# Norm factors applied behind the projections, and page tokens added up on VectorE, in a hybrid decoder step

## The chip, the cores and the metric

One NeuronCore of one Trainium2 chip. The metric is the device time of one execution, in microseconds (us). A profile records one execution on the same core.

## The reference

One inference step of a two-layer decoder trunk: 512 prompt positions and 8 sample tokens, 520 columns in all, with a model width of 2048.

The even layer is x += W_out [ gMLP(h) silu(z_a) | Pool(h) silu(z_b) ] with h = RMSNorm(x) and [u | v | z_a | p | z_b] = h W_in, 5120 columns. gMLP norms v per head of 128 channels, mixes positions by a causal 128x128 matrix per head and multiplies by u. Pool takes trailing means over 2, 4, 8 or 16 positions, minus the token, and maps them.

The odd layer is x += W_out (NSA(h) silu(z)), with a second RMSNorm and a projection to 16 query heads, three pairs of K and V with 4 heads each, gates and z. One of its three branches attends to means of K and V over blocks of 64 tokens. For the samples these means come from a paged cache: 8 samples, 16 pages each, 128 tokens per page, a K row and a V row of 512 values per token. What matters here is

```
rmsnorm(x, g) = x * rsqrt(mean(x * x) + eps) * g
h @ W_in      = the projections of both layers
means         = the K and V rows of each page, summed over 64 tokens, / 64
```

All tensors are f32.

## The kernel before

Activations stand transposed: 16 tiles `A[:, k, :]` of 128 channels by 520 columns. A matrix product of full accuracy is made of three products of a shorter format: the weights are split into a high part (`w_hi`, ScalarE, `split_hi`, L348) and a low remainder (`w_lo`, VectorE, `split_lo`, L354), and the activations into `act_hi` and `act_lo` likewise. A weight tile is 128 output columns. For each tile `main` (L360) runs over two halves of 260 columns and 16 k with three matmuls each, 96 in all. Two weight slots alternate, so the high part of tile c+1 can be cast only when tile c-1 has been multiplied. Each half of the result has its own bank, and the next tile's half waits until the bank has been read.

The start: four blocks of 128 rows of x and the 8 sample rows are loaded into two slots of `x_stage`, turned by TensorE and copied into `A` (L732 to L760). ScalarE squares the 16 tiles, VectorE adds them up, TensorE sums over the channels with a matrix of ones, ScalarE takes the root and VectorE the reciprocal, for 520 columns on all partitions (`norm_act` L647, `norm_dve` L663, `norm_pe` L686). Then VectorE scales each tile by gain and factor, ScalarE casts the high part and VectorE subtracts the low part. Only then does the first tile begin. The odd layer's norm is built in the same way behind the even output projection.

The even input projection is 4 groups (`PG`) of ten tiles in the order v, u, za, v, u, za, p, p, zb, zb (`EV`, L402). ScalarE takes the results out of the banks (`evac_act` L377, `evac_p` L1297), with SiLU for the z tiles. Behind u stands the head norm of v (`square_v`, `norm_v` L1632) on ScalarE, VectorE and GpSimd, behind za the spatial product and its gate (`add_bias`, `gate_a`), behind p the pooling chain (`pool_chain` L1663) and behind zb the pool gate (`gate_m` L1693). On VectorE the order is written out by hand: in tile c it subtracts the low part of weight tile c+1, and then does the work that belongs to tile c (L1708 to L1719).

Between these matmuls TensorE sums pages. In each of a group's first eight tiles SP loads four pages (`page_units` L495), for K and V into one buffer each (`cmp_pages`, 128 tokens on the partitions, 4 pages of 512 values). `page_sums` (L817) multiplies each page by a block matrix, 32 columns of the array per page and 512 moving columns, twice per tile: after step 11 of 32 for K and after step 27 for V (`between`, L831). After eight units ScalarE copies the sums out and writes them to memory with one transfer each for K and V (`stage_means` L1307).

The even output projection is 16 tiles; VectorE adds the residual (`out_rows` L1723). Its inputs are split into high and low parts when the even input stage is over (`split_act_act`, `split_act_dve`). Behind the odd norm come 24 tiles of K and V, 16 of queries, the gates and 16 z tiles, the latter woven into the samples' attention; then the prompt's attention and the odd output projection.

```
wait(pe, sem(f"pages_landed{kv}"), 64 * (8 * i + c) + 64)
...
def between(step):
    if c < 8 and step in (11, 27):
        page_sums(i, c, step // KT)
```

Of the kernel before, what the change touches and what calls it, by code (L numbers as in the profile page):

```python
# [59 lines left out]
def _lay_consts():  # L60
# [32 lines left out]
    bm[p, 14 + p // 64] = 1.0 / 64  # L93
# [28 lines left out]
def build(nc, I, O, xT_scr, x1_scr, szT_scr, means_scr, qT_scr, kT_scr):  # L122
    ctx = ExitStack()
    with ctx:
# [54 lines left out]
        TLP, o = at("pool_tail", o, [PAD, P])  # L179
        TLS, o = at("pool_tail_s", o, [NS, P])  # L180
        SS, o = at("v_sumsq", o, [P, 5])
        SR, o = at("v_rstd", o, [P, 5])
        FIX, o = at("pool_fix", o, [P, PAD])
# [5 lines left out]
        STR, o = at("pool_state_raw", o, [NS * PAD, AH * P])  # L189
        TRIL, o = at("tril_t", o, [P, P])  # L190
        DI8, o = at("diag8", o, [P, NS])
        PGT, o = at("cmp_pages", o, [P, 2, 4, 512])
        BM, o = at("page_blocks", o, [P, 46])

        o = E_OFF
        SQ, o = at("sq", o, [P, 2, T])
        RS, o = at("rstd", o, [P, T])
        TM, o = at("norm_tmp", o, [P, 2, T])
        SQA, o = at("sq_sum", o, [P, T])

# [21 lines left out]
        NRV, o = at("new_v", o, [1, 512])  # L222
# [7 lines left out]
        L1_OFF = o  # L230
        SC, o = at("scores", o, [P, SEQ + PAGES * P + 1])
# [128 lines left out]
        def main(pe, n, half, between=None, split=None):  # L360
# [3 lines left out]
            for b in range(2):  # L364
                wait(pe, evac[b], n + 1)
                for k in range(KT):
                    if split is not None and b == 0:
                        pe.wait_ge(sem("lo_done"), KT * split + k + 1)
                    for q, (w_, x_) in enumerate(((WH, HH), (WH, HL), (WL, HH))):
                        ins = nc.tensor.matmul(MP[:, b, 0:HALF], w_[:, slot, k, :], x_[:, k, b * HALF:(b + 1) * HALF],  # L370
                                               start=(k == 0 and q == 0), stop=(k == KT - 1 and q == 2))
# [5 lines left out]
        def evac_act(act, n, dst, func=None):  # L377

            for b in range(2):
                wait(act, mm_done, 2 * n + b + 5)  # L380
                half_ = dst[:, b * HALF:(b + 1) * HALF]
                if func is None:
                    ins = nc.scalar.copy(half_, MP[:, b, 0:HALF])  # L383
                else:
                    ins = nc.scalar.activation(half_, MP[:, b, 0:HALF], func)
                ins.then_inc(evac[b], 1)

# [92 lines left out]
        def _(sp):  # L480
# [14 lines left out]
            def page_units(i, c):  # L495

                pages = [page_at(nc.sync, "cache_cmp_kv", 32 * i + 8 * s4 + c) for s4 in range(4)]
                for kv in range(2):
                    wait(sp, sem("pages_used"), 16 * i + 2 * c + kv + 1)
                    for s4 in range(4):  # L500
                        nc.sync.dma_start(PGT[:, kv, s4], pages[s4][:, kv * 512:(kv + 1) * 512]).then_inc(
                            sem(f"pages_landed{kv}"), 16)

            sp.wait_ge(sem("table_landed"), 16)
            with sp.Fori(0, PG) as i:
                for c, (kind, e) in enumerate(EV):
                    n, half = tile_no(N_EVEN_IN, 10, i, c)
                    col = nc.sync.snap(EV_COL[kind] + (2 * i + e) * P, min_val=0, max_val=4992)
                    load_w(sp, n, half, w_even[:, :, bass.ds(col, P)])
                    if c >= 2:  # L510
                        page_units(i, c - 2)
# [53 lines left out]
            for kv in range(2):  # L565
                sp.wait_ge(sem(f"means_out{kv}"), 16 * PG + 16)
# [80 lines left out]
        def norm_act(act, r):  # L647


            for k in range(KT if r == 0 else 0):  # L650
                if k >= 2:
                    act.wait_ge(sem("norm_added"), k - 1)
                nc.scalar.activation(SQ[:, k % 2], A[:, k, :], ACT.Square).then_inc(sem("norm_sq"), 1)
            act.wait_ge(sem("norm_summed"), r + 1)
            nc.scalar.activation(two(RS[:]), X[:, 2:4, 0:HALF], ACT.Sqrt, bias=eps_t[:, 0:1],
# [1658 lines left out]
```

## Time and profile before

| What | Value |
|---|---|
| Median of 3 runs | 2226.86 us (2226.35 to 2229.04) |
| The profiled execution | 2225.52 us |
| Its span, first to last instruction | 2223.9 us |
| Mean granted TensorE clock | 0.978 |
| TensorE, matmuls | 2124.3 us busy, 96% |
| VectorE | 824.4 us busy, 37% |
| ScalarE | 738.2 us busy, 33% |
| GpSimd | 402.8 us busy, 18% |
| Read from and written to memory | 335.67 and 49.21 MB |

Times in the profile are microseconds from the start of the span. PE is TensorE, DVE VectorE, ACT ScalarE, POOL GpSimd, SP SyncE; a q behind the name is the engine's sequencer. `out<-in` names the tensors of an instruction, xN how many there are. A granted clock of 1.00 is 2.4 GHz, 0.50 is 1.2 GHz. A matmul's duration is longer than the distance to the next one, since matmuls are pipelined.

### The profile page before, as it was taken

What the parts mean: (1) busy time and instruction counts of PE and PEld (TensorE: products, weight loads), DVE (VectorE), ACT (ScalarE), POOL (GpSimd) and SP (SyncE); (2) the same over time, 40 slices, a digit from 0 to 9 for tenths busy, and PEclk for the clock granted to TensorE, in tenths of its full rate; (3) what the DMA queues carried; (4) which work ended last, traced back from release to release, by engine and by line L of the source; (5) the groups of instructions that cost most, each with busy time, mean ns of one, the idle gap of its engine ahead of it and who ended that gap; (6) DMA issues with size and microseconds to landing.
All of it is one profiled execution on the core that took longest, in us unless ns stands there. A gap on an engine that the chain in (4) does not pass through costs nothing.

```text
span 2223.9 us, 47460 instructions
## 1 busy us (share of the span) xinstructions
PE 2124.3 (96%) x17752; PEld 1885.1 (85%) x17752; DVE 824.4 (37%) x1230; ACT 738.2 (33%) x1211; POOL 402.8 (18%) x570
## 2 busy tenths in 40 slices
PE   3799999999999997999999999999999989999999
PEld 2689889898889996999999999988877755558999
DVE  4524233242243335322333332333333356775221
ACT  3322112222131223222222233455554445564221
POOL 2010101101000000542343555011222110000000
PEclk7799999999999997999999999999999999999999
DMA  7565766657724453555543335678888641113442
GB/s 242 176 204 156 238 199 196 203 164 232 221 80 140 142 178 108 153 152 174 159 148 96 112 102 161 209 254 290 277 278 296 220 126 48 48 29 103 121 137 81
DMA packets 374978, 369.88 MB, mean 166 GB/s; under 512 B 17793, under 2 KB 289354, under 8 KB 374034
## 3 DMA queue, kind: packets, MB, share of 16 engines
q1 hardware_dynamic: 338562, 287.25, 43.0%
q0 software_dynamic: 20640, 63.51, 8.6%
q10 hardware_dynamic: 15616, 16.98, 2.2%
q8 instruction: 101, 1.65, 0.3%
q14 instruction: 59, 0.48, 0.1%
HBM read 335.67 MB, written 49.21 MB: 173 GB/s over the span
## 4 chain that ended last, share of the span: by engine, by line
PE 86%; DVE 5%; DMA 3%; issue 2%; SPq 1%; ACT 1%; POOLq 0%; ACTq 0%; POOL 0%; DVEq 0%
PE main L370 57%; PE main L933 7%; PE acc L823 3%; PE aux L1141 3%; PE aux L1014 3%; PE main L1184 2%; PE aux L1027 2%; PE acc L1209 2%; PE acc L1076 1%; DMA v_ring<-cache_sel_kv 1%; PE aux L873 1%; PE acc L1058 1%; DVE act_lo L681 1%; DVE a_max L2023 1%; SPq L558 1%
## 5 line engine op out<-in xcount | busy, mean ns | idle before, releaser
L370 PE MATMUL main<-act_hi,w_hi 128*128 128x260 f32 x3584 | 1036.5, 289 | 32.6 <-DVE act_lo L681 17.1
L370 PE MATMUL main<-act_hi,w_lo 128*128 128x260 f32 x3584 | 1017.3, 284 | 0.0
L370 PE MATMUL main<-act_lo,w_hi 128*128 128x260 f32 x3584 | 1017.2, 284 | 0.0
L370 PEld LDWEIGHTS main<-act_hi,w_hi 128*128 128x128 f32 x3584 | 679.6, 190 | 98.6 <-issue 70.9
L370 PEld LDWEIGHTS main<-act_lo,w_hi 128*128 128x128 f32 x3584 | 680.9, 190 | 0.2
L370 PEld LDWEIGHTS main<-act_hi,w_lo 128*128 128x128 f32 x3584 | 680.7, 190 | 0.0
L357 DVE TENSOR_TENSOR w_lo<-w_raw,w_hi 128x2048 fp32r<-128x2048 f32 x128 | 295.6, 2310 | 287.6 <-ACT w_hi L352 283.0
L352 ACT CAST w_hi<-w_raw 128x2048 fp32r<-128x2048 f32 x128 | 243.9, 1906 | 53.4 <-issue 24.9
L933 PE MATMUL main<-act_hi,w_hi 128*128 128x260 f32 x512 | 163.4, 319 | 0.0
L933 PE MATMUL main<-act_hi,w_lo 128*128 128x260 f32 x512 | 146.0, 285 | 0.0
L933 PE MATMUL main<-act_lo,w_hi 128*128 128x260 f32 x512 | 145.7, 285 | 0.0
L1490 ACT COPY sel_k_t<-aux 128x512 f32<-128x512 f32 x160 | 92.0, 584 | 153.4 <-PE aux L1014 149.3
L383 ACT COPY head_t<-main 128x260 f32<-128x260 f32 x80 | 30.1, 376 | 332.4 <-PE main L370 330.2
L933 PEld LDWEIGHTS main<-act_hi,w_hi 128*128 128x128 f32 x512 | 97.2, 190 | 27.1 <-issue 26.9
L2255 POOL DMA_DIRECT2D v_ring<-cache_sel_kv x128 | 68.8, 538 | 280.3 <-PE acc L1076 225.7
L1014 PE MATMUL aux<-ident,k_ring 128*128 128x128 f32 x640 | 97.0, 274 | 1.9 <-DMA k_ring<-cache_sel_kv 1.9
L933 PEld LDWEIGHTS main<-act_lo,w_hi 128*128 128x128 f32 x512 | 97.7, 191 | 0.0
L933 PEld LDWEIGHTS main<-act_hi,w_lo 128*128 128x128 f32 x512 | 97.5, 190 | 0.0
L1752 DVE TENSOR_REDUCE head_ss<-head_sq 128x5 f32<-128x640 f32 x28 | 23.0, 822 | 186.3 <-ACT head_sq L1386 186.3
L1184 PE MATMUL main<-probs_t,v_static 128*128 128x512 f32 (+3 forms) x256 | 89.8, 440 | 1.8 <-ACT probs_t L1538 1.8
L1141 PE MATMUL aux<-k_t,q_cmp 128*128 128x128 f32 (+3 forms) x256 | 90.2, 439 | 0.7 <-ACTq L1517 0.7
L2205 POOL TENSOR_TENSOR head_rows<-head_rows,qk_gain 128x640 f32<-128x640 f32 x28 | 84.5, 3017 | 32.4 <-DVE head_rows L1754 32.4
(286 smaller groups left out, 2093.8 us busy)
## 6 DMA issues: line engine op xcount, KB each, us to landing
cmp_pages<-cache_cmp_kv SPq DMA_DIRECT2D x256, 256.0 KB, 3.8
w_raw<-w_in_odd SPq DMA_DIRECT2D x56, 1024.0 KB, 5.6
w_raw<-w_in_even SPq DMA_DIRECT2D x40, 1024.0 KB, 5.7
k_ring<-cache_sel_kv SPq DMA_DIRECT2D x128, 256.0 KB, 4.0
v_ring<-cache_sel_kv POOLq DMA_DIRECT2D x128, 256.0 KB, 4.9
w_raw<-w_out_even SPq DMA_DIRECT2D x16, 1024.0 KB, 6.7
win_kv_sample_out<-state_win_kv SPq DMA_DIRECT2D x8, 2044.0 KB, 10.0
w_raw<-w_out_odd SPq DMA_DIRECT2D x15, 1024.0 KB, 7.1
```

What stands on the lines that cost most here:

```text
L352: nc.scalar.copy(WH[:, slot], RAW[:, slot]).then_inc(w_hi, 1)
L357: nc.vector.tensor_tensor(WL[:, slot], RAW[:, slot], WH[:, slot].bitcast(F32), ALU.subtract).then_inc(w_split, 1)
L370: ins = nc.tensor.matmul(MP[:, b, 0:HALF], w_[:, slot, k, :], x_[:, k, b * HALF:(b + 1) * HALF], start=(k == 0 and q == 0), stop=(k == KT ...
L823: ins = nc.tensor.matmul(Y[32 * s4:32 * s4 + 32, kv, :], BM[:, 14 - 2 * c:46 - 2 * c], PGT[:, kv, s4, :], start=(c == 0), stop=(c == 7))
L933: ins = nc.tensor.matmul(MP[:, b, 0:HALF], w_[:, n % 2, k, :], x_[:, k, b * HALF:(b + 1) * HALF], start=(k == 0 and r == 0), stop=(k == KT ...
L1014: ins = nc.tensor.transpose(X[:, j % 2, h * P:(h + 1) * P], KR[:, g % 8, h * P:(h + 1) * P], ident[:])
L1027: ins = nc.tensor.matmul(X[32 * g:32 * g + 32, 2 + p % 2, 0:2 * P], QP[:, smp, g, :], SKT[:, (10 * smp + p) % 3, g, :], start=True, stop=True)
L1141: nc.tensor.matmul(X[:, w % 4, 0:(j + 1) * P], QC[:, e, j * P:(j + 1) * P], KTS[:, br, i, 0:(j + 1) * P], start=True, stop=False)
L1184: ins = nc.tensor.matmul(o_[:, m * P:SEQ], VB[:, i % 2, br, m, :], PT_[:, br, m, m * P:SEQ], start=(br == 0 and m == 0), stop=False)
L1490: nc.scalar.copy(SKT[:, g // 2 % 3, :, (j % 2) * P:(j % 2 + 1) * P], X[:, j % 2, :].rearrange("p (g t) -> p g t", g=KV)).then_inc(sem("k_e ...
L2205: pseq2.do(nc.gpsimd.tensor_tensor(kn, kn, GQ[:, gain].unsqueeze(1).to_broadcast([P, 5, P]), ALU.mult))
L2255: nc.gpsimd.dma_start(VR[:, g % 8], page[:, 512:1024]).then_inc(sem(f"v_landed{g // 2 % 4}"), 16)
```

## The change

There are five parts.

- The norm factor leaves the activations. `act_hi` and `act_lo` are split from gain times x, and the factor, one per column, is multiplied where a result leaves its bank. This is done by VectorE (`evac_scaled`) for the even input tiles, the K, V and query tiles, the gates and z. ScalarE's evacuations go; SiLU and sigmoid run on ScalarE in place, behind VectorE's evacuation of both halves.
- The sums of squares of the even norm come from the rows of x before they are turned (ScalarE, with accumulation), so the reload of a slot of `x_stage` also waits for that. Root and reciprocal are taken on 128 rows by 5; a diagonal matrix and a matrix of ones spread the factor over the partitions. This happens between the groups of the first tile. In the odd norm the sums come from the added squares by five small matmuls.
- The first tiles of the three projections run in groups of four k over both halves (`main_grouped`). For the first even input tile the weights are split in four chunks. For the even output the first four k have a buffer of their own (`act_first`); for the odd projection the first four k are split during the last output tile.
- Pages are loaded with four consecutive tokens on one partition, 32 partitions per page. VectorE adds the four in two steps (`add_pages`); TensorE then sums 128 columns per matmul instead of 512. The unit moves from tile c to tile c+1 of the group, and the sums stand after steps 14 and 30 instead of 11 and 27. The sums of a group now lie turned in the partitions, and ScalarE writes them with 7 transfers each for K and V.
- Loops over the four groups are written out on SP, ScalarE and VectorE, and so is the first of the four K and V passes on TensorE.

The core of the diff:

```diff
-    bm[p, 14 + p // 64] = 1.0 / 64
+    bm[p, 8 + p // 16] = 1.0 / 64
...
+        def main_grouped(pe, n, half, split, first=False, chunks=False, after=None):
+
+            slot = half[1]
+            if not chunks:
+                wait(pe, w_split, n + 3)
+            for k0 in range(0, KT, FIRST):
...
+                for b in range(2):
+                    if k0 == 0:
+                        wait(pe, evac[b], n + 1)
+                    for k in range(k0, k0 + FIRST):
+                        if b == 0:
+                            pe.wait_ge(sem("lo_done"), KT * split + k + 1)
+                        for q, (w_, x_) in enumerate(operands(slot, k, first)):
...
+        def evac_scaled(dve, n, b, dst, rstd):
+
+            wait(dve, mm_done, 2 * n + b + 5)
+            cols = slice(b * HALF, (b + 1) * HALF)
+            nc.vector.tensor_tensor(dst[:, cols], MP[:, b, 0:HALF], rstd[:, cols], ALU.mult).then_inc(evac[b], 1)
...
+                sp.wait_ge(sem("x_squared"), j - 1)
...
+            def page_unit(tile):
+
+                unit = 8 * (tile // 10) + tile % 10 - 1
+                pages = [page_at(nc.sync, "cache_cmp_kv", 4 * unit + r) for r in range(4)]
                 for kv in range(2):
...
+                    sp.wait_ge(sem("pages_used"), 2 * unit + kv + 1)
+                    for r in range(4):
+                        src = pages[r][:, kv * 512:(kv + 1) * 512].rearrange("(p j) c -> p j c", j=4)
+                        nc.sync.dma_start(PGT[32 * r:32 * r + 32, kv], src).then_inc(sem(f"pages_landed{kv}"), 16)
...
+                    due = 1 if n == 1 else n - 2
+                    if (n == 1 or n > 3) and 1 <= due % 10 <= 8:
+                        page_unit(due)
...
+        def hi_gained(k, gain):
+
+            nc.scalar.activation(HH[:, k], A[:, k, :], ACT.Copy, scale=gain[:, k:k + 1]).then_inc(sem("hi_done"), 1)
+
+        def lo_gained(dve, q, k, gain):
+
+            dve.wait_ge(sem("hi_done"), KT * q + k + 1)
+            nc.vector.scalar_tensor_tensor(out=HL[:, k], in0=A[:, k, :], scalar=gain[:, k:k + 1],
+                                           in1=HH[:, k].bitcast(F32), op0=ALU.mult,
+                                           op1=ALU.subtract).then_inc(sem("lo_done"), 1)
...
+            def page_sums(i, u, kv):
+
+                group, low = u // 2, u % 2
+                pe.wait_ge(sem(f"pages_added{kv}"), 2 * (8 * i + u) + 2)
+                if u == 0:
+                    pe.wait_ge(sem(f"means_staged{kv}"), i + 1)
+                for q in range(4):
+                    at_ = 32 * ((group + q) % 4)
+                    ins = nc.tensor.matmul(Y[at_:at_ + 32, kv, q * P:(q + 1) * P], BM[:, 8 - 8 * low:40 - 8 * low],
+                                           PGT[:, kv, 0, q * P:(q + 1) * P], start=(low == 0), stop=(low == 1))
                 ins.then_inc(sem("pages_used"), 1)
...
-                        if c < 8 and step in (11, 27):
-                            page_sums(i, c, step // KT)
...
+                        if 1 <= c <= 8 and step in (14, 30):
+                            page_sums(i, c - 1, step // KT)
...
+            def add_pages(i, c, kv):
+
+                if not 1 <= c <= 8:
+                    return
+                g = 8 * i + c - 1
+                dve.wait_ge(sem(f"pages_landed{kv}"), 64 * g + 64)
+                nc.vector.tensor_tensor(PGT[:, kv, 0:2], PGT[:, kv, 0:2], PGT[:, kv, 2:4], ALU.add).then_inc(
+                    sem(f"pages_added{kv}"), 1)
+                dve.wait_ge(sem(f"pages_added{kv}"), 2 * g + 1)
+                nc.vector.tensor_tensor(PGT[:, kv, 0], PGT[:, kv, 0], PGT[:, kv, 1], ALU.add).then_inc(
+                    sem(f"pages_added{kv}"), 1)
+
+            def evac_even(i, c, kind, e):
...
+                for b in range(2):
+                    evac_scaled(dve, n, b, {"v": VT, "u": UT, "za": SZ, "zb": SZ}[kind], RSE)
+                    if b == 0:
+                        add_pages(i, c, 1)
...
+            for i in range(PG):
                 seq.loop(i, 2 + 14, 0)
                 for c, (kind, e) in enumerate(EV):
                     nn, nhalf = tile_no(N_EVEN_IN, 10, i, c + 1)
                     split_lo(dve, nn, nhalf)
+                    add_pages(i, c, 0)
+                    evac_even(i, c, kind, e)
                     if kind == "u":
                         norm_v(i, e)
```

## Rows read from the trace of the kernel before

**Rows 1.** Windows, even input projection: length, busy time by engine, clock, DMA share, GB/s

```profile
80.00:620.00 540.00, 534.89 (x4299) 470.60 (x4299) 159.77 (x155) 120.08 (x159) 63.26 (x64) 0.99 0.66 201
```

**Rows 2.** Waits of TensorE by releaser: us in total, times, longest

```profile
PE acc L823 <- DMA cmp_pages<-cache_cmp_kv: 5.1, 2, 4.2
```

**Rows 3.** Chain of waits in one group: start, us, what

```profile
327.69 5.94 PE main L370 x48
333.63 0.99 PE acc L823 x8
...
336.47 11.51 PE main L370 x96
```

**Rows 4.** Timeline of TensorE: first matmuls of tiles, and one page sum

```profile
250.00 0.37 PE L370 MATMUL main<-act_hi,w_hi 128*128 128x260 f32 x1
...
265.00 0.37 PE L370 MATMUL main<-act_hi,w_hi 128*128 128x260 f32 x1
...
278.95 0.28 PE L370 MATMUL main<-act_hi,w_hi 128*128 128x260 f32 x1
...
283.35 0.64 PE L823 MATMUL acc<-cmp_pages,page_blocks 128*32 128x512 f32 x4
...
322.23 0.28 PE L370 MATMUL main<-act_hi,w_hi 128*128 128x260 f32 x1
```

**Rows 5.** Timeline of VectorE, weight subtractions, and of GpSimd, one gain product

```profile
255.29 2.28 DVE L357 TENSOR_TENSOR w_lo<-w_raw,w_hi 128x2048 fp32r<-128x2048 f32 x1
...
255.64 3.35 POOL L2154 TENSOR_TENSOR v_norm<-v_norm,v_gain 128x640 f32<-128x640 f32 x1 [1.55 <-DVE v_norm L1639]
...
268.29 2.28 DVE L357 TENSOR_TENSOR w_lo<-w_raw,w_hi 128x2048 fp32r<-128x2048 f32 x1
...
281.57 2.29 DVE L357 TENSOR_TENSOR w_lo<-w_raw,w_hi 128x2048 fp32r<-128x2048 f32 x1 [11.00 <-ACT w_hi L352]
...
329.41 2.29 DVE L357 TENSOR_TENSOR w_lo<-w_raw,w_hi 128x2048 fp32r<-128x2048 f32 x1
```

**Rows 6.** Timeline of TensorE, sample stage: 16 matmuls of 128 columns, and the next

```profile
1481.67 0.64 PE L1076 MATMUL acc<-v_ring,p_t 128*32 128x128 f32 x16
1482.25 0.39 PE L933 MATMUL main<-act_hi,w_hi 128*128 128x260 f32 x1
```

**Rows 7.** Groups by line: durations in ns (min/median/max), or busy us and mean ns

```profile
L701 DVE TENSOR_TENSOR sq_sum<-sq_sum,sq x30: 693/699/702, 36.3 to 839.0; 128x520 f32<-128x520 f32 x30
...
L672 DVE SCALAR_TENSOR_TENSOR norm_tmp<-act,gain_even,rstd x16: 754/760/761, 54.7 to 77.3; 128x520 f32<-128x520 f32 x16
...
L352 ACT CAST w_hi<-w_raw 128x2048 fp32r<-128x2048 f32 x128 | 243.9, 1906 | 53.4 <-issue 24.9
```

**Rows 8.** Windows of TensorE alone, around stalls: length, busy, clock, DMA share, GB/s

```profile
95.80:100.30 4.50, 4.49 (x20) 0.50 1.10 322
...
649.30:653.30 4.00, 3.99 (x19) 0.57 0.47 138
...
1714.40:1716.70 2.30, 0.04 (x4) 1.00 1.00 339
1716.70:1725.00 8.30, 8.30 (x63) 0.59 0.80 304
```

**Rows 9.** Start: the sample rows' load (chain of waits), the work behind tile 1 (timeline)

```profile
25.39 5.20 DMA x_stage<-x_sample
...
107.31 0.71 PE L778 MATMUL aux<-ident,v_t 128*128 128x128 f32 x5
```

**Rows 10.** Timeline of ScalarE's queue: one transfer of page means

```profile
349.66 0.34 ACTq L1313 DMA_DIRECT2D means_scr<-u_t  x1
```

**Rows 11.** Chain of waits around the even output projection: start, us, what

```profile
644.03 1.77 PE aux L813 x8
649.31 188.05 PE main L370 x1536
...
888.20 0.55 PE aux L873 x5
```

More of the change, by code:

```diff
@@ new lines, in norm_diag, with norm_bcast @@
+        def norm_diag(act, r, rows, diag):
+            act.wait_ge(sem("norm_rstd"), r + 1)
+            for j in range(TT):
+                nc.scalar.activation(diag[:, j * P:(j + 1) * P], ident[:], ACT.Copy, scale=rows[:, j:j + 1])
+            nc.scalar.activation(diag[0:NS, SEQ:T], ident[0:NS, 0:NS], ACT.Copy,
+                                 scale=rows[0:NS, TT:5]).then_inc(sem("norm_diag"), 1)
+        def norm_bcast(pe, r, diag):
+            pe.wait_ge(sem("norm_diag"), r + 1)
+            nc.tensor.matmul(X[:, 2, :], ones[:], diag[:, 0:SEQ], start=True, stop=True)
+            nc.tensor.matmul(X[:, 3, 0:NS], ones[0:NS, :], diag[0:NS, SEQ:T], start=True,
+                             stop=True).then_inc(sem("norm_spread"), 1)
@@ new lines, in norm_keep, with norm_cols @@
+        def norm_keep(act, r, rstd):
+            act.wait_ge(sem("norm_spread"), r + 1)
+            nc.scalar.copy(rstd[:, 0:SEQ], X[:, 2, :])
+            nc.scalar.copy(rstd[:, SEQ:T], X[:, 3, 0:NS]).then_inc(sem("norm_ready"), 1)
+        def norm_cols(pe):
+            pe.wait_ge(sem("norm_added"), 2 * KT)
+            for j in range(5):
+                rows = min(P, T - j * P)
+                ins = nc.tensor.matmul(X[0:rows, 0, j:j + 1], SQA[:, j * P:j * P + rows], ones[:, 0:1], start=True,
@@ L882, in turn_back, with odd_after, kv_pass @@
                 ins.then_inc(sem("back_turned"), 1)
-            with pe.Fori(0, KV) as i:
+            def odd_after(group):
+                if group == 1:
+                    norm_cols(pe)
+                if group == 2:
+                    norm_bcast(pe, 1, DGO)
+            def kv_pass(i, first):
                 for c, (kind, col0, br) in enumerate(KVT):
                     n, half = tile_no(N_KV, 6, i, c)
-                    main(pe, n, half, None, 2 if c == 0 else None)
+                    if first and c == 0:
+                        main_grouped(pe, n, half, 2, after=odd_after)
+                    else:
+                        main(pe, n, half)
                     for t_ in ([c - 1, 5] if c == 5 else [c - 1] if c else []):
@@ L1327, in copy_tail @@
                 nc.scalar.copy(TLS[:], X[0:NS, 1, 0:P]).then_inc(sem("tail_copied"), 1)
-            with act.Fori(0, PG) as i:
+            for i in range(PG):
                 for c, (kind, e) in enumerate(EV):
@@ L1705, in _ @@
             dve.wait_ge(sem("xT_out"), 16)
-            with dve.Fori(0, PG) as i:
+            for i in range(PG):
                 seq.loop(i, 2 + 14, 0)
@@ L1748, in _, with evac_head @@
             dve.sem_inc(sem("vm_used"), 1)
+            def evac_head(tile, m):
+                n, (_, to) = tile
+                wait(dve, sem("head_turned"), m + 1)
+                dve.wait_ge(sem("head_pads"), 4)
+                for b in range(2):
+                    evac_scaled(dve, n, b, KTT[:, to], RSO)
             def norm_head(m, kq, slot):
@@ L1807, in _ @@
             split_lo(dve, N_Z, (N_Z // 2, N_Z % 2))
+            for b in range(2):
+                evac_scaled(dve, N_GATE, b, GTT, RSO)
             q_norm(KV, 0)
```

380 lines of the change are left out of this document (227 added, 153 removed).

## The prediction, made before the change was run

> **What bounds the kernel now.** I read the windows of the even input projection first (its 40 tiles): TensorE is busy 534.9 of 540 us there at full clock [rows 1]. So anything that TensorE is made to wait for is added to the time, and anything taken off it is gained. Then the waits of TensorE by releaser: pages from the cache cost it 5.1 us in two waits of 64 [rows 2]; today's page sums hardly wait. Third, the chain of waits inside one group of ten tiles: half a tile is 5.94 us, its page sums 0.99 us, a tile without sums 11.51 us [rows 3]. A half tile with its sums thus takes 6.93 us against 5.755, so one page sum costs 1.175 us. Fourth, the timeline of TensorE and of VectorE side by side, since the change puts VectorE's work in front of TensorE's page sums [rows 4, 5].
>
> **Part 1: shorter page sums (gain 41 us).** A sum of 512 columns becomes 128 columns with the same eight matmuls on 32 columns of the array. That form stands in the sample stage: 16 of them take 0.58 us (1481.67 to 1482.25), eight 0.29 [rows 6]. Gain 0.99 - 0.29 = 0.70 us, new cost 1.175 - 0.70 = 0.475 us. Counted from the end of tile 1 (part 4 has the start), before runs 60 sums there and after 62, because they move one tile back: 60 x 0.70 - 2 x 0.475 = 41 us.
>
> **Part 2: what the sums now wait for (loss 115 us).** The new order on VectorE is: second evacuation and follow-up work of tile c-1, low half of weight tile c+1, then both adds for K, then the first evacuation of tile c. TensorE wants the K sum after 15 of 32 steps; before, it started it after 12 steps at 283.35 in the tile that began at 278.95, that is at 4.40 us, so now at 4.40 + 3 x 0.36 = 5.48 us. The adds: 512 elements take 0.69 us by the 520-element sum; the 2048-element subtraction takes 2.29, so 1024 take about 1.23; with 0.15 between them, 2.07 us [rows 5, 7]. With 0.1 us ahead and 0.1 behind, TensorE can start 2.27 us after VectorE ends the weight subtraction. That end is measured for each kind of tile [rows 4, 5]:
> - behind v: tile starts 278.95, subtraction ends 283.86. ScalarE's copy, which held its cast back by 0.28, is gone: 283.58 + 2.27 = 285.85, wanted at 284.43, wait 1.4 us. Twice per group.
> - behind u (head norm in between): starts 250.00, ends 257.57; 259.84 against 255.48, wait 4.4. Twice.
> - behind za: starts 265.00, ends 270.57. Here SiLU now runs only after VectorE's second evacuation and delays the cast by some 0.4 once (a table load): waits 2.8 and 2.4.
> - behind p (pool chain of 5.9 us): starts 322.23, ends 331.70; 333.97 against 327.71, wait 6.2. Twice.
>
> One group: 2.8 + 8.8 + 5.2 + 12.4 = 29.2 us, four groups 117; without the wait of tile 1, 115 us. What is queued behind the adds on VectorE: the first evacuation, which TensorE needs only at the next tile (6 us later), and the V adds, ready before step 31. These add nothing. The pages themselves: SP issues them behind weight tile c+3 and four table reads, after the previous sum; they land around the start of the next tile, ahead of the subtraction's end, so they are covered by VectorE's lateness.
>
> **Part 3: the clock behind each wait (loss 36 us).** After the stall of 4.2 us, the longest for pages [rows 2], TensorE ran 4.5 us at granted 0.50, the lower level (1.2 GHz): 2.25 us lost. After 3.5 us without work behind 645.8 it ran 4.0 us at 0.57: 1.7 lost. The 2.3 us behind 1714.4 cost 8.3 x 0.41 = 3.4 [rows 8]. I take 2.0 for each of the 16 waits over 4 us and 0.5 for the eight of 2.4 to 2.8: 36 us; bounds 0 and 16 x 2.25 + 8 x 3.4 = 63.
>
> **Part 4: the start (gain 36 us).** Before, tile 1 ends at 107.31 [rows 9]. After: squaring 128 rows of 2048 costs ScalarE about 1.95 us each (its 2048-column cast is 1.91 [rows 7]), and x tiles two and three are reloaded only behind them, 2.6 to 3.3 us later; the sample rows, issued at 25.39 and 5.20 under way [rows 9], land near 32.8. ScalarE then squares these, copies, and begins the high halves near 36; VectorE, behind the spatial weights' masks, near 39. VectorE is the pace: 16 x 0.76 + 4 x 0.69 + 0.4 = 15.3, so 54.5 [rows 7]. Then the next weights' low half, 57. Tile 1 starts at 57.1 and takes 11.51 + 2 x 0.475 + a wait of 1.9: 71.5. Gain 35.8. Bounds 29 (TensorE at the lower clock through tile 0) and 40 (loads not delayed).
>
> **Part 5: the other borders.** Each group's eighth tile now issues 14 small transfers of means from ScalarE instead of two, at 0.34 us or more each [rows 10]; the next cast waits behind them, then the subtraction, then the evacuation that sits behind it on VectorE. Slack covers three groups nearly (0.2 us each); in the last, four more casts stand in line: 3 us. Together 3.5. Even output: before, from 645.80 to 837.36 for 16 tiles of 11.51 (184.2), 7.4 over [rows 11]. After, the first four k are split early and only k = 4 to 15 are paced by subtractions: about 1.4 over, gain 6. Odd norm: before, two tiles are through at 888.20, 50.8 after the end of the last against 23.0: 27.8 over. After, ScalarE waits for the sums (6.6 us in), root and diagonal follow (to 13), the last low half is done near 17, the next weights 22.4, the first evacuation 23, where the second tile starts; with some 2 us of low clock, 14 over; gain 14, bounds 8 and 18. The moved evacuations of the k, q and z tiles I cost at nothing (bounds -1 and 3): TensorE has a half tile, 5.8 us, until it needs the bank; without that cover each would cost the 0.45 us of an evacuation.
>
> **Sum** against the profiled execution (2225.5 us): -36 - 41 + 115 + 36 + 3.5 - 6 - 14 = +58, so 2283.5; the median of the runs is 1.3 above that execution, so 2285 us.
>
> **A rule weighed.** The gain product on GpSimd runs from 255.64 to 258.99 beside VectorE's subtraction of 255.29, which took 2.28 us; the same one with nothing beside it took 2.29 [rows 5]. So I take no contention. The Trainium skill, SBUF — State Buffer, section "Who interferes with whom", says that a VectorE instruction with two SBUF inputs and a GpSimd instruction that reads SBUF block each other for the whole instruction. By that rule, on which the trace shows nothing on VectorE's side, the adds behind u would stand until GpSimd is done.
>
> **The rivals.**
> - The clock does not fall (its activity between waits keeps it up): 2285 - 36 = 2249. For it: 0.57 on average behind the 3.5 us, so falls can be short. Against: each of the three stalls brought one. 15%.
> - The adds wait for GpSimd behind u: 258.99 - 257.57 = 1.4 us, eight times, +11: 2296. 5%. The rule above gives this.
> - The pages come late, as each piece now fills 32 partitions rather than 128: if they land 4 us later, VectorE itself waits, some 2 us more per unit, 32 units, +64: 2349. The trace shows no such load; the unchanged bytes speak against. 8%.
> - Faster: VectorE is ready much earlier than the rows say, so that every sum waits like those behind v, 1.4 us, with no fall of the clock: 31 x 1.4 = 43, sum -36 - 41 + 43 + 3.5 - 6 - 14 = -50: 2177. The gains together are 93.5, so it decides at 3.0 us lost per wait, clock included; I have 4.9. The place is the K sum in every page tile. It needs the follow-up work of u and p to be hidden, and it stands ahead in a strict order. 10%.
>
> My forecast has 62%. The range 2238 to 2322 takes in it with its bounds (clock 0 to 63, start, norm), and the first two rivals; late pages and the faster case, 18%, stay out. Faster by over 0.2% (what a measurement of this kernel can tell from no change) 0.10, within 0.02 (the edge towards the faster case), slower 0.88.
>
> **What would show it.** Right: TensorE's waits list a new one on VectorE's page add, about 32 times and some 117 us, longest near 6 behind p; granted clock under 1 many times between 60 and 700 us; first matmul near 40, tile 1 over near 72; page sums of 0.29 us. Wrong: that wait is under 60 us, or the page add's own wait is on the DMA, or the even input stage ends before 645 us.

## The result, and the profile after

The changed kernel took 2268.68 us (median of four runs, 2265.11 to 2272.61), before on the same chip 2226.61: a ratio of 1.0194, 95% interval [1.0166, 1.0222]. It is slower, and by less than forecast (2285). The profiled execution took 2265.1 us (span 2263.5; before 2223.9), so it holds the whole loss: 39.6 us.

Windows of the changed kernel, by stage (length, busy time by engine, granted clock, DMA share, GB/s). The first begins at the end of the tile whose end stood at 107.31 [rows 9] and answers to [rows 1]; the others are even output, odd norm and the rest [rows 11].

```profile
80.91:700.57 619.66, 534.91 (x4345) 506.97 (x4342) 322.86 (x375) 97.44 (x90) 61.55 (x63) 0.93 0.72 172
700.57:886.91 186.34, 184.41 (x1539) 183.96 (x1539) 71.18 (x83) 48.51 (x48) 8.16 (x15) 1.00 0.51 150
886.91:923.71 36.80, 30.27 (x208) 28.38 (x208) 15.16 (x21) 15.69 (x25) 4.55 (x9) 0.86 0.47 138
923.71:2263.50 1339.79, 1308.93 (x11368) 1146.63 (x11366) 547.63 (x995) 477.58 (x827) 312.57 (x452) 1.00 0.51 157
```

The first of these stages in the kernel before, between the same two points (that of [rows 1] is a round stretch inside it):

```profile
107.31:645.80 538.49, 537.60 (x4330) 476.27 (x4328) 165.99 (x164) 121.66 (x162) 61.60 (x63) 1.00 0.64 194
```

Against before that is -26.4 us at the start (80.91 against 107.31), +81.2 in the rest of the even input projection (619.7 against 538.5), -5.2 in the even output, -14.0 in the odd norm, +4.1 behind it. TensorE's share of the long stage fell to 86%, and its granted clock from 1.00 to 0.93.

Waits of TensorE in the changed kernel; the first answers to [rows 2]:

```profile
PE acc L873 <- DVE cmp_pages L1817: 84.8, 31, 4.4
PE aux L788 <- DMA x_stage<-x_prompt: 21.5, 3, 12.3
PE main L415 <- DVE v_t L426: 5.3, 1, 5.3
```

And the page sums of its second group that stood (timeline of TensorE; in brackets the idle time ahead), behind v, u, za, v, u, za, p and p in this order:

```profile
235.78 0.42 PE L873 MATMUL acc<-cmp_pages,page_blocks 128*32 128x128 f32 x8 [1.20 <-DVE cmp_pages L1817]
253.34 0.66 PE L873 MATMUL acc<-cmp_pages,page_blocks 128*32 128x128 f32 x8 [4.38 <-DVE cmp_pages L1817]
270.63 0.42 PE L873 MATMUL acc<-cmp_pages,page_blocks 128*32 128x128 f32 x8 [1.26 <-DVE cmp_pages L1817]
284.14 0.43 PE L873 MATMUL acc<-cmp_pages,page_blocks 128*32 128x128 f32 x8 [0.84 <-DVE cmp_pages L1817]
301.64 0.66 PE L873 MATMUL acc<-cmp_pages,page_blocks 128*32 128x128 f32 x8 [4.31 <-DVE cmp_pages L1817]
318.44 0.43 PE L873 MATMUL acc<-cmp_pages,page_blocks 128*32 128x128 f32 x8 [1.02 <-DVE cmp_pages L1817]
335.53 0.66 PE L873 MATMUL acc<-cmp_pages,page_blocks 128*32 128x128 f32 x8 [4.39 <-DVE cmp_pages L1817]
354.72 0.66 PE L873 MATMUL acc<-cmp_pages,page_blocks 128*32 128x128 f32 x8 [4.16 <-DVE cmp_pages L1817]
```

The same eight matmuls take 0.42 us behind a short stand and 0.66 behind a long one: the lower clock is in these rows. The chain of waits ahead of the last of them, which answers to the order that the prediction wrote down for VectorE:

```profile
345.50 0.85 DVE chain L1775
...
350.60 2.20 DVE w_lo L373
352.80 1.15 DVE cmp_pages L1814
...
353.97 0.70 DVE cmp_pages L1817
...
354.72 0.66 PE acc L873 x8
```

Pool chain 5.1 us, low half 2.2, adds 1.9: TensorE stands behind all three. At the start, the chain shows two transfers, of which the prediction had the first landing earlier and the second not at all:

```profile
14.52 14.10 DMA x_stage<-x_prompt
...
41.78 21.30 DMA xT_scr<-act
...
63.16 0.09 DVE w_lo L373
```

### The profile page after: what moved, and what is told of

It is laid out like the page before. It is cut to its first block, busy times and chain, and to the rows that moved or that the text cites. A ratio compares the mean times of both kernels' runs of the same rounds, so it can differ in the third digit from the quotient of the medians.

```text
span 2263.5 us, 46404 instructions
## 1 busy us (share of the span) xinstructions
PE 2107.2 (93%) x17762; PEld 1911.2 (84%) x17762; DVE 987.6 (44%) x1517; ACT 674.6 (30%) x1042; POOL 401.2 (18%) x570
## 4 chain that ended last, share of the span: by engine, by line
PE 74%; DVE 12%; DMA 5%; issue 3%; ACT 3%; ACTq 1%; POOL 1%; SPq 1%; POOLq 0%; DVEq 0%
PE main L415 48%; PE main L1002 6%; DVE w_lo L373 3%; PE aux L1210 3%; PE aux L1083 2%; PE main L1253 2%; DVE cmp_pages L1814 2%; DMA v_ring<-cache_sel_kv 2%; PE acc L1278 2%; PE aux L1096 2%; PE acc L873 1%; PE acc L1145 1%; ACT w_hi L368 1%; DMA x_stage<-x_prompt 1%; PE aux L928 1%
## 5 line engine op out<-in xcount | busy, mean ns | idle before, releaser
L415 PE MATMUL main<-act_hi,w_hi 128*128 128x260 f32 x3368 | 981.4, 291 | 8.0 <-DVE v_t L426 5.3
L415 PE MATMUL main<-act_lo,w_hi 128*128 128x260 f32 x3368 | 966.4, 287 | 0.0
L415 PE MATMUL main<-act_hi,w_lo 128*128 128x260 f32 x3368 | 965.1, 287 | 0.0
L415 PEld LDWEIGHTS main<-act_hi,w_hi 128*128 128x128 f32 x3368 | 651.0, 193 | 24.7 <-issue 15.9
L415 PEld LDWEIGHTS main<-act_lo,w_hi 128*128 128x128 f32 x3368 | 650.6, 193 | 0.2
L415 PEld LDWEIGHTS main<-act_hi,w_lo 128*128 128x128 f32 x3368 | 650.0, 193 | 0.0
L373 DVE TENSOR_TENSOR w_lo<-w_raw,w_hi 128x2048 fp32r<-128x2048 f32 x127 | 290.7, 2289 | 201.5 <-ACT w_hi L368 192.2
L1002 PE MATMUL main<-act_hi,w_hi 128*128 128x260 f32 x512 | 162.5, 317 | 0.0
L1002 PE MATMUL main<-act_hi,w_lo 128*128 128x260 f32 x512 | 145.2, 284 | 0.0
L1002 PE MATMUL main<-act_lo,w_hi 128*128 128x260 f32 x512 | 145.1, 283 | 0.0
L426 DVE TENSOR_TENSOR head_t<-main,rstd_odd 128x260 f32<-128x260 f32 x80 | 34.0, 426 | 205.8 <-PE main L415 205.8
L1002 PEld LDWEIGHTS main<-act_hi,w_hi 128*128 128x128 f32 x512 | 96.5, 188 | 26.9 <-issue 26.7
L873 PE MATMUL acc<-cmp_pages,page_blocks 128*32 128x128 f32 x512 | 30.3, 313 | 84.8 <-DVE cmp_pages L1817 84.8
L1002 PEld LDWEIGHTS main<-act_lo,w_hi 128*128 128x128 f32 x512 | 97.0, 190 | 0.0
L1002 PEld LDWEIGHTS main<-act_hi,w_lo 128*128 128x128 f32 x512 | 96.8, 189 | 0.0
L1490 ACT ACTIVATE head_sq<-aux 128x640 f32<-128x640 f32 x28 | 19.7, 704 | 253.9 <-PE aux L928 253.9
```

The costliest lines, as they stand in the source:

```text
L373: nc.vector.tensor_tensor(WL[:, slot], RAW[:, slot], WH[:, slot].bitcast(F32), ALU.subtract).then_inc(w_split, 1)
L415: ins = nc.tensor.matmul(MP[:, b, 0:HALF], w_, x_[:, b * HALF:(b + 1) * HALF], start=(k == 0 and q == 0), stop=(k == KT - 1 and q == 2))
L873: ins = nc.tensor.matmul(Y[at_:at_ + 32, kv, q * P:(q + 1) * P], BM[:, 8 - 8 * low:40 - 8 * low], PGT[:, kv, 0, q * P:(q + 1) * P], start= ...
L1002: ins = nc.tensor.matmul(MP[:, b, 0:HALF], w_[:, n % 2, k, :], x_[:, k, b * HALF:(b + 1) * HALF], start=(k == 0 and r == 0), stop=(k == KT ...
```

## The experiments

The ratios below are to the kernel before, measured beside each batch on its chip (2224.7 to 2227.5 us).

**e1, later sums.**

```diff
-if 1 <= c <= 8 and step in (14, 30):
-    page_sums(i, c - 1, step // KT)
+if 2 <= c <= 9 and step == 2:
+    page_sums(i, c - 2, 1)
+if 1 <= c <= 8 and step == 29:
+    page_sums(i, c - 1, 0)
```

> The K page sum moves from behind step 14 to behind step 29 of its tile, the V sum from behind step 30 to behind step 2 of the next tile; nothing else changes. Theory (TensorE stands at step 14 because VectorE has not come to the adds yet, and each long stand drops the granted clock): VectorE ends the adds at most 10 us into a tile (5.4 us for step 14 plus the 4.4 us waited behind u and p), step 29 comes at 10.8 us, so the 85 us of waits on the page adds fall under 5 us, the stretches at granted 0.5 between 81 and 700 us vanish (26 to 30 us lost in them), and the whole is 2269 - 85 - 28 = 2156 us, range 2150 to 2170. Rival A (the pages land late, the adds are only the messenger): pages are loaded 5 us later here, so the waits stay over 40 us and the whole over 2210. Rival B (VectorE's 1.9 us of adds per half tile delay its other work): the wait reappears at the weight tile's low half or at the evacuations, whole over 2185.

Measured 2179.2 us, ratio 0.978 [0.975, 0.981]: the place of the sums is worth 90 us, but 23 of those expected are missing. Waits of TensorE, then of VectorE, in e1:

```profile
PE acc L873 <- DVE cmp_pages L1819: 19.5, 18, 2.9
```

```profile
DVE cmp_pages L1816 <- DMA cmp_pages<-cache_cmp_kv: 114.6, 56, 6.4
```

The theory holds for the greater part. The rest is rival A's: VectorE now waits for the pages themselves, ahead of 56 of its 64 first adds. Of rival B's waits little is there: 4.1 us for evacuations and 3.1 for a low half.

**e2, the norm part alone**, with before's page loads, block weights, sums and means:

```diff
-pe.wait_ge(sem(f"pages_added{kv}"), 2 * (8 * i + u) + 2)
+pe.wait_ge(sem(f"pages_landed{kv}"), 64 * (8 * i + u) + 64)
...
+for s4 in range(4):
+    ins = nc.tensor.matmul(Y[32 * s4:32 * s4 + 32, kv, :], BM[:, 14 - 2 * u:46 - 2 * u],
+                           PGT[:, kv, s4, :], start=(u == 0), stop=(u == 7))
...
-add_pages(i, c, 0)
```

> Only the norm part of the change: the page sums are those of before (eight pages' whole rows, 512 columns, no adds on VectorE, two transfers of means per group), one tile later than before. Theory: the page part costs 85 (waits) + 28 (clock) - 38 (shorter sums) + 2 (means in 14 pieces), net +77, so without it 2269 - 77 = 2192; worked from the other side, before's 2226.6 - 26 (start) - 5 (even output) - 14 (odd norm) + 4 (rest) = 2185. Expected 2180 to 2198, no wait over 10 us in all on the pages. Rival (the evacuations moved to VectorE cost something in the even input projection too, hidden under the page waits): over 2205.

Measured 2182.9 us, 0.981 [0.979, 0.984]. The page part alone thus costs 0.038 of the time, 85 us, and the norm part gains 42. The same stage in e2 (windows) lasts 0.8 us longer than before (538.5), with two page sums more in it, and holds no idle time, so the evacuations moved to VectorE are free there:

```profile
79.26:618.55 539.29, 539.29 (x4346) 476.46 (x4345) 200.00 (x253) 98.66 (x93) 62.33 (x63) 1.00 0.63 198
```

**e3, K sum behind step 20.**

```diff
-if 1 <= c <= 8 and step in (14, 30):
+if 1 <= c <= 8 and step in (20, 30):
```

> Only the K page sum moves, from behind step 14 to behind step 20, that is 6 x 0.36 = 2.2 us later; the V sum stays behind step 30. The waits behind v and za (about 1 us) go, the sixteen behind u and p shrink from about 4.3 to 2.1 us: 85 becomes 34. Theory 1 (every stand of 2 us or more drops the clock, at a cost that does not depend on its length): sixteen stretches at granted 0.5 stay, whole 2269 - 51 = 2218 us. Theory 2 (a stand of 2.1 us is too short to drop it): no such stretches, whole 2269 - 51 - 28 = 2190 us. Theory 3 (the low stretch is as long as the stand): half of the 28 us goes, 2204 us.

Measured 2199.7 us, 0.989 [0.985, 0.992], between theories 2 and 3. The waits came out as worked out:

```profile
PE acc L873 <- DVE cmp_pages L1817: 34.8, 17, 2.3
```

The clock fell behind nine of the sixteen stands of 2.0 to 2.3 us, behind the others not. Windows of e3: a stand and what followed, then another one (the columns end with the granted clock, DMA share, GB/s):

```profile
132.84:135.03 2.19, 0.08 (x4) 0.08 (x8) 2.16 (x3) 0.00 (x0) 0.86 (x2) 1.00 1.02 256
...
136.20:139.50 3.30, 3.30 (x17) 3.30 (x17) 1.92 (x2) 0.00 (x0) 0.00 (x0) 0.50 0.90 227
162.94:165.18 2.24, 0.08 (x4) 0.08 (x8) 2.21 (x4) 0.00 (x0) 0.00 (x0) 1.00 0.33 74
165.18:168.60 3.42, 3.42 (x34) 3.22 (x35) 2.03 (x3) 0.00 (x0) 0.00 (x0) 1.00 1.14 313
```

17 matmuls in 3.3 us against 34 in 3.4. The seven stands without a fall took 2.23 to 2.25 us, and eight of the nine with one only 2.00 to 2.19, so the length alone does not decide. None of the three theories says which stand brings the fall; that stays open.

**e4, GpSimd's product after the adds.**

```diff
+pool.wait_ge(sem("pages_added0"), 2 * (8 * i + 1 + 3 * e) + 2)
 nc.gpsimd.tensor_tensor(VN[:], VN[:], vg, ALU.mult).then_inc(sem("v_ready"), 1)
```

> GpSimd's gain product of the head norm waits until VectorE has ended the two K adds; its loop over the groups is written out for that. Nothing else changes. In the changed kernel the eight first adds behind u take 2.55 us, the other 56 take 1.22, and in all eight GpSimd's product (3.32 us) runs beside them. Theory (the two block each other): all 64 first adds take 1.22 us, the eight waits behind u shrink from 4.3 to 3.0 us, the product alone takes about 3.32 - 1.92 = 1.4 us (it was blocked by the weight subtraction as long as that ran), and the whole is 2269 - 8 x 1.33 = 2258 us; the clock still falls sixteen times. Rival (the adds behind u are slow for another reason, such as pages arriving in memory): still 2.55 us, whole 2269.

Measured 2251.7 us, 1.011 [1.009, 1.013]: 17 us less by the medians, where 11 were expected, and 12.0 less by the two profiled executions (2253.1 against 2265.1). First adds and gain products (groups by line, ns minimum/median/maximum), in the changed kernel, then in e4:

```profile
L1814 DVE TENSOR_TENSOR cmp_pages<-cmp_pages x64: 1215/1218/2555, 71.1 to 677.7; 128x1024 f32<-128x1024 f32 x64
...
L2344 POOL TENSOR_TENSOR v_norm<-v_norm,v_gain x8: 3319/3320/3326, 86.1 to 617.9; 128x640 f32<-128x640 f32 x8
```

```profile
L1814 DVE TENSOR_TENSOR cmp_pages<-cmp_pages x64: 1212/1217/1297, 70.3 to 663.5; 128x1024 f32<-128x1024 f32 x64
...
L2345 POOL TENSOR_TENSOR v_norm<-v_norm,v_gain x8: 1541/1548/1557, 89.2 to 610.7; 128x640 f32<-128x640 f32 x8
```

The two do block each other: apart, the slow adds drop from 2.55 to 1.22 us and the product from 3.32 to 1.55. The stands behind u shrink from 4.3 to 2.8 in seven of eight cases, 0.3 more than the block alone; GpSimd's loop, written out, answers the head norm that much sooner (VectorE waits 1.61 us for it on average, not 1.86). TensorE's stands for page adds fell by 11.6 us in all, from 84.8 to

```profile
PE acc L873 <- DVE cmp_pages L1817: 73.2, 31, 4.4
```

which is about the gain of the profiled execution; the medians' 5 us more are not traced.

**e5, adds first.**

```diff
+add_pages(i, c, 0)
 split_lo(dve, nn, nhalf)
-add_pages(i, c, 0)
```

> VectorE does the two K adds ahead of the next weight tile's low half, not behind it; the page sums stay behind steps 14 and 30. Theory (the wait is VectorE's order, follow-up work plus 2.29 us of subtraction plus 2 us of adds): the 2.29 us drop out of every wait. Behind v and za (0.8 to 1.0 us) nothing is left; behind p 4.2 becomes 1.9 to 2.1; behind u 4.3 becomes 1.2 to 2.6 us, for GpSimd's product now meets the second add. Waits 85 become 25 to 38 us, fewer falls of the clock; whole 2190 to 2212. Rival (the subtraction then comes late instead): waits of the main matmuls on the low half of the weights of over 15 us, whole over 2225.

Measured 2232.7 us, 1.0025 [1.001, 1.004]: 36 us gained, which leaves it 21 above the range. Waits of TensorE and of VectorE in e5:

```profile
PE acc L873 <- DVE cmp_pages L1817: 56.5, 25, 3.4
```

```profile
DVE cmp_pages L1814 <- DMA cmp_pages<-cache_cmp_kv: 55.2, 30, 6.3
```

The order on VectorE matters, but asking for the pages 2.3 us sooner meets transfers that have not landed. The rival's time (over 2225) came, but not by its cause: the only stand for a low half is 1.8 us.

**e6, wait for the write of the transposed input moved**, and **e7, own buffers for the input tiles.**

```diff
-dve.wait_ge(sem("xT_out"), 16)
 for i in range(PG):
...
+    if i == 0 and e == 0: dve.wait_ge(sem("xT_out"), 16)
     add_bias(i, e)
```

> VectorE's wait for the write of the transposed input moves from ahead of the even input projection to the first instruction that writes over that data (the first bias add, in the third tile). Theory: TensorE's stand of 5.3 us ahead of the second tile's second half goes, as the low half of the second weight tile no longer waits for a transfer that lands at 63 us; the first tile behind the start ends at 76 us instead of 80.9, whole 2264. Rival (the second weight tile itself lands too late for more): tile ends after 79 us.

```diff
-for j in range(2, 5):
-    sp.wait_ge(sem("x_turned"), 4 * (j - 1))
-    sp.wait_ge(sem("x_squared"), j - 1)
...
+for j in range(4):
+    nc.sync.dma_start(XS[:, j] if j < 2 else XT2[:, j - 2], xp[j]).then_inc(x_sem[j], 16)
+nc.sync.dma_start(XT4[:], I["x_sample"]).then_inc(x_sem[4], 16)
```

> The third and fourth tile of the prompt's input and the sample rows get buffers of their own (in the room of the activations, still unused then), so they are loaded at once and not behind ScalarE's squares. Theory: TensorE's stand of 12.3 us from 16.1 to 28.4 us shrinks to 4 us or less, as 4 MB of input at the 400 GB/s that the first 45 us show land near 20 us; high halves start near 33 instead of 41.8, and the first tile behind the start ends near 73 (the write of the transposed input, 21 us, starts earlier as well); whole 2261. Rival (DMA is the limit at the start, loads of parameters stand in the way): tile ends after 78 us.

Neither gained: 2271.2 us (1.020 [1.018, 1.023]) and 2268.3 (1.019 [1.017, 1.022]). The stands named did go, and the next load took their place. Chain of waits in e6, then in e7:

```profile
55.81 10.52 DMA w_raw<-w_in_even
...
68.29 2.29 DVE w_lo L373
...
72.50 0.65 PE acc L873 x8
```

```profile
16.60 23.43 DMA w_raw<-w_in_even
```

In e6 the third weight tile lands at 66.3 and makes the K sum stand 5.0 us, since the adds stand behind its low half; in e7 the first lands at 40.0, 23.4 after its issue, and the third at 65.0. Both rivals' end times came (the tile ended at 82.1 and 79.9), though in e6 it was the third weight tile and not the second. The 400 GB/s that e7's theory counted on were not there: over its first 45 us e7 moved 289 GB/s, at a DMA share of 0.91.

**e8, all moves** (e4, e5, e6, e7, K sum behind step 20, means staged a tile later).

> All moves together: K adds ahead of the low half, K sum behind step 20 (V as it was), GpSimd's product behind the K adds, the moved wait of e6, the buffers of e7, and the staging of the means one tile later behind ScalarE's next cast (with the first four casts of the even output). Theory: behind u and p the adds end 7.5 us into a tile, step 20 comes at 7.6: waits on the page adds under 8 us in all, no falls of the clock, which is 2200 (K sum at step 20) - 30 - 17 = 2153; the start gives 12 more and the means 2: 2139 us, 0.96 of before. Rival A (DMA is the next limit: in e1 VectorE waited 115 us for pages, with DMA full for most of the stage): VectorE waits for pages over 60 us and TensorE over 20 us for page adds, whole 2155 to 2180. Rival B (the low halves come late behind the adds): waits of over 10 us for them, whole over 2160.

Measured 2200.9 us, 0.989 [0.987, 0.991], far from 2139. Rival A has the mechanism and understated the price:

```profile
DVE cmp_pages L1811 <- DMA cmp_pages<-cache_cmp_kv: 104.3, 41, 7.6
```

TensorE stood 49.2 us in 45 page sums. So with VectorE out of the way the pages were next. Are the bytes too many, or is their transfer slow? Windows 200:560 of before, the changed kernel and e1:

```profile
200.00:560.00 360.00, 359.12 (x2890) 318.30 (x2889) 107.00 (x103) 82.23 (x107) 42.52 (x45) 1.00 0.66 202
```

```profile
200.00:560.00 360.00, 316.49 (x2574) 300.98 (x2574) 181.05 (x207) 57.67 (x53) 37.22 (x41) 0.93 0.72 171
```

```profile
200.00:560.00 360.00, 347.08 (x3005) 330.40 (x3005) 209.50 (x244) 63.95 (x55) 47.90 (x47) 1.00 0.95 211
```

202 GB/s cost before 0.66 of the DMA engines' time, 211 cost e1 0.95: 306 against 222 GB/s at full share. The bytes are the same; each page now goes to 32 neighbouring partitions instead of 128, with four rows on each.

At the start the two edits of e6 and e7 did gain together. The transposes behind the first tile began at 80.75 in the changed kernel and 7.5 us sooner in e8, where the adds no longer stand behind the low half:

```profile
73.23 0.71 PE L822 MATMUL aux<-ident,v_t 128*128 128x128 f32 x5
```

**e9, pages spread.**

```diff
-bm[p, 8 + p // 16] = 1.0 / 64
+bm[p, 8 + 2 * (p % 4) + p // 64] = 1.0 / 64
...
-nc.sync.dma_start(PGT[32 * r:32 * r + 32, kv], src)
+nc.sync.dma_start(PGT[r::4, kv], src)
```

> Each page's 128 tokens, four to a partition as in the changed kernel, go to every fourth partition of all 128 instead of to 32 neighbouring ones (with the block weights renumbered); the bytes, the pieces of 2 KB and every wait stay. Between 200 and 560 us the DMA engines are busy 0.66 of the time for 202 GB/s before, that is 306 GB/s at full share, and 0.72 for 171 GB/s, 237 at full share, in the changed kernel. Theory (32 neighbouring partitions make a page's transfer slow): the share falls to 171 / 306 = 0.56, pages land in 3.8 us instead of 5.0, VectorE's 5.4 us of waiting for pages go; but as TensorE waits for VectorE's order of work, the 85 us of waits stay and the whole is 2262 to 2272 us. Rival (four rows per partition are slow wherever they go): share 0.72, landing 5.0.

Measured 2266.5 us, 1.018 [1.016, 1.020], as the theory has it: no gain yet, but 172 GB/s now at a share of 0.57. Windows of e9, then landing times (median, us) of the page loads before, in the changed kernel and in e9, same stretch:

```profile
200.00:560.00 360.00, 316.83 (x2576) 301.35 (x2575) 180.20 (x206) 57.65 (x53) 37.23 (x41) 0.93 0.57 172
```

```profile
cmp_pages<-cache_cmp_kv SPq DMA_DIRECT2D x164, 256.0 KB, 3.7
```

```profile
cmp_pages<-cache_cmp_kv SPq DMA_DIRECT2D x137, 256.0 KB, 5.0
```

```profile
cmp_pages<-cache_cmp_kv SPq DMA_DIRECT2D x136, 256.0 KB, 3.6
```

**e10, e1 with spread pages.**

> e1 with the pages of e9: K sum behind step 29, V sum behind step 2 of the next tile. Theory (e1 missed 2156 because the pages, loaded later and slowly, became the next limit): VectorE's 115 us of waiting for pages fall under 30, TensorE's remaining waits (27 us) under 6, whole 2179 - 22 - 3 = 2154 us, range 2146 to 2165. Rival (the adds are late for VectorE's own order of work): waits stay over 15 us, whole over 2170.

Measured 2154.6 us, 0.967 [0.966, 0.969]. No stand for a page add is left, and VectorE's waits for pages fell from 114.6 to

```profile
DVE cmp_pages L1816 <- DMA cmp_pages<-cache_cmp_kv: 30.6, 18, 3.1
```

That settles e1: what it missed was the transfer's form, not VectorE's order of work.

**e11, the best.** Spread pages, K sum behind step 26, e4's wait, and the means one tile later (in the last group the first four casts of the even output stand ahead of them):

```diff
 split_hi(act, nn, nhalf)
+if c == 9:
...
+    stage_means(i, 0, UT)
...
+    stage_means(i, 1, VT)
```

> The pages of e9, the K sum behind step 26 (9.8 us into a tile, when the adds behind p end; V stays at step 30), GpSimd's product behind the K adds (e4), and the means staged one tile later, behind ScalarE's next cast. Theory: waits on the page adds under 6 us, no wait for the low half at the end of the last group, no fall of the clock in the even input projection behind the start: 2269 - 85 - 28 - 2 + 3 = 2157, less 1 to 8 for loads that land sooner at the start: 2150 us, range 2142 to 2162, 0.966 of before. Rival (VectorE's order is now the bound): waits over 15 us, whole over 2170.

Measured 2147.5 us, 0.965 [0.963, 0.966]: faster than both kernels, by 80 us than before beside it and by some 120 than the changed one. The stage in e11, between the same two points as above:

```profile
79.05:582.12 503.07, 501.97 (x4347) 477.62 (x4345) 321.52 (x377) 97.17 (x91) 48.72 (x63) 1.00 0.70 214
```

1.1 us idle in 503, at full clock throughout. It is the measure for the changed kernel's stage: 619.7 - 503.1 = 116.6 us lost there, 84.8 of them standing.

**e12, e11 with e6 and e7.**

> e11 with the two edits of e6 and e7 at the start: own buffers for the later input tiles, and VectorE's wait for the write of the transposed input moved to the third tile. Alone they gained nothing, because each uncovered the next load (the first weight tile landed at 40.0 us in e7, the third at 66.3 in e6, with DMA full). Theory (the start is bound by the bytes of its loads): the first tile behind the start ends at most 3 us sooner than the 79.6 us of e11, whole 2143 to 2148. Rival (the two block each other's gain, and together they give what each was to give): the tile ends near 73, whole 2138 to 2141.

Measured 2143.0 us, 0.964 [0.962, 0.966]; the interval overlaps that of e11, so a gain is not shown. The whole lies at the edge of the theory's range, but in the profiled execution the tile ended at 69.7, 9.3 us sooner than in e11 and sooner than the rival said; of that, 6.0 were left in the whole. Chain of e12:

```profile
16.71 19.59 DMA w_raw<-w_in_even
```

The first weights land 3.7 us sooner than in e7, with the pages spread. Spread pages alone moved the end of the tile little (e9: the transposes began at 79.48, 1.3 us sooner than in the changed kernel), and e8, with both edits and the pages not spread, had 7.5 us, so most of it goes with the two edits together. A run with these two edits alone, and e8 with spread pages, are missing.

## Why the prediction was right or wrong

The direction and the mechanism were right: the gains together were outweighed by TensorE standing behind VectorE's adds, with the clock falling behind each long stand. e1, e3, e5, e10 and e11 each move the time by moving that stand, and e2, without adds, has neither stands for pages nor falls of the clock in that stage. The sum was 18 us too high (+57.5 as the terms add up, which the prediction rounded to 58, against +39.6). That it was not further off is in part luck: the waits alone were 30 us too high, and the start, the sums and the evacuations, forecast some 19 us too favourably, took part of that back. The terms:

- **Shorter sums, -41:** -35.6 by TensorE's busy time in this stage, 502.0 us in e11 against 537.6 before. A sum thus costs about 0.56 us, not 0.475; in the chain its eight matmuls took 0.36 us, where I had taken 0.29 from [rows 6].
- **Waits, +115: the term that was mis-sized most.** 84.8 us in 31. One group was put at 29.2 and measured 21.6. Behind v 1.4 became 1.0 and behind u 4.4 became 4.35; behind za 2.6 became 1.1 and behind p 6.2 became 4.3. Causes are seen in rows. The adds with their gaps took 1.92 us, not 2.27. The pool chain took 5.1 us, not 5.9. Its instructions last as long as before, but the gaps between them shrank; I put that down to the loop over the groups, which the diff writes out (e4 points the same way for GpSimd's loop), but no run shows it for VectorE. Another 0.7 us behind p lie ahead of the chain. Before, it waited for ScalarE's copy out of the bank and began 1.24 us into the tile that starts at 322.23 [rows 4]; now VectorE takes the result out itself, and it begins 0.59 us in (345.50). Before, then after:

```profile
323.47 0.84 DVE L1672 TENSOR_TENSOR chain<-pool_in 128x654 f32<-128x654 f32 x1 [9.62 <-ACT pool_in L1305]
```

```profile
344.91 0.37 PE L415 MATMUL main<-act_hi,w_hi 128*128 128x260 f32 x1
```

Behind za another 1.1 us are missing; there the low half ended 4.9 us into the tile, where I had 5.6, and the rest was not traced.
- **u came out right because two errors cancelled.** The block by GpSimd added 1.33 us that I had taken as none; an earlier low half (it ended 6.7 us into the tile, where I had 7.6) and the shorter adds took about as much away.
- **Clock, +36:** 32.9: with the same matmuls TensorE was busy 534.9 us in this stage and 502.0 in e11, where the clock did not fall. The clock fell sixteen times, once for each stand over 4 us, as forecast; for the eight behind za (1.0 to 2.0 us), which I had put at 2.4 to 2.8, it did not.
- **Start, -36:** -26.4, below the bounds I gave (29 to 40). The reload of x was issued 2.6 us later than before, as reckoned, but was under way for 14.1 us instead of 9.7, so it landed 7.0 us later, at 28.6; tile 0 began at 45.4 and not near 40. Before:

```profile
11.94 9.71 DMA x_stage<-x_prompt
```

VectorE's wait for the write of the transposed input stands ahead of its loop in both kernels. Before, that write was issued at 33.7, took 15.6 us and was done long before VectorE came to that tile's weights at 82.1; now it was issued at 41.8, took 21.3, and held the second weight tile's low half until 63.2. The prediction passed over that line. By e6 and e7 lifting either wait alone gains nothing.
- **Means, +3.5:** in the last group one stand of 1.9 us, where I had put 3. It lies in the window of the even output.
- **Even output, -6, and odd norm, -14:** -5.2, that stand included, and -14.0. The second is the window of 36.8 us above against 50.8 [rows 11].
- **Moved evacuations, 0 (bounds -1 and 3):** +4.1 behind the odd norm, all of it idle time. e2, which has the norm part alone, is 5.4 us longer there than before (1341.1 us), so it goes with the norm part; which of its waits it is was not taken apart.

The rivals. "The clock does not fall" is out. **"The adds wait for GpSimd behind u" is right as a mechanism**: eight adds at +1.33 us, 10.7 in all, and e4 removes it. My reading of [rows 5] failed in this: there VectorE's subtraction had begun first, so it was GpSimd's product that stood, 3.35 us long for 1.55 of work. The row showed the block, on the other engine. This is what the Trainium skill, SBUF — State Buffer, section "Who interferes with whom", says when read to its end: of two such instructions the one that issues first keeps the pair of ports that both engines share for all of its time. Both of this case's rows agree, 2.55 us for 1.22 and 3.32 for 1.55.

"Pages late" was right in its premise and wrong in its time. A page in 32 partitions did land later (5.0 us instead of 3.7 in the same stretch), but VectorE waited only 5.4 us for it in this kernel, its own lateness covering the rest:

```profile
DVE cmp_pages L1814 <- DMA cmp_pages<-cache_cmp_kv: 5.4, 5, 2.1
```

I had written that the unchanged bytes speak against it; e9 shows that not the bytes but their places count. The Trainium skill, the same page, section "Door 1: The DMA port swizzle", states that a range of 32 neighbouring partitions reaches half of the ports, 189 against 328 GB/s for a transfer of 1 MiB. The direction agrees here, 237 against 306 GB/s at full share; the size is less, and these figures count all transfers of the stretch, the weights' too.

"Faster" failed as a forecast for this diff. Its condition, follow-up work that does not stand ahead of the sum, is what e11 makes true, together with pages that land sooner, and e11 is faster.

## What to carry to other kernels

When work is moved ahead of a bound engine, ask where in that engine's order its result is wanted: behind step 14 the adds cost 117 us of stands and low clock, behind step 26, with pages that land in time, 1.1 us of idle time were left. Lifting one wait shows the next: here VectorE's order, then the form of the page transfer. The order alone was worth 90 us (e1); the form alone nothing that shows in the time (e9), and 25 us once the sums stood later (e10 against e1). And when two instructions overlap, look at both of them for the stretch; the one that began first looks innocent.

## What was not expected of the hardware

- VectorE's add of two operands and GpSimd's product exclude each other: 1.22 us becomes 2.55, 1.55 becomes 3.32, depending on which began first.
- The same bytes in the same 2 KB pieces take the DMA engines more time when a page goes to 32 neighbouring partitions: 171 GB/s at a share of 0.72, against 172 at 0.57 when spread, about a quarter more over all transfers of the stretch.
- Stands of 2.0 to 2.3 us brought the clock down nine times of sixteen in e3, stands over 4 us every time in the changed kernel. In e4 one stand of 2.0 us brought it down and one of 2.8 did not.
